# Two adaLN blocks loaded as 16 units of 2 MB, and a fourth late adaLN block, in a DiT layer on eight cores

## The chip, the cores and the metric

The kernel runs on eight cores of one Trainium2 chip. Every core executes the same program on its own copy of the weights and computes 64 of the 512 latent tokens. The metric is the device time in microseconds of the slowest core. The engines and queues that the text names are TensorE (PE), VectorE (DVE), ScalarE (ACT), GpSimd (POOL), SyncE (SP, which here only issues transfers), and the DMA engines behind the queues.

## What is computed

One layer of a diffusion transformer, in float32. `D` is 2048, there are 512 latent tokens and 256 context tokens, heads are 128 wide, and the hidden width of the feed-forward part (FFN) is 5632.

```
mod  = silu(c)     @ w_ada + b_ada      # 6 blocks of 2048: sh1 sc1 gt1 sh2 sc2 gt2
modc = silu(c_ctx) @ w_ada + b_ada      # context: only its first two blocks are used
h  = rms(x)   * g_mix_pre * (1 + sc1)  + sh1
hc = rms(ctx) * g_mix_pre * (1 + csc1) + csh1
p  = h @ w_in     # keys/values A, keys/values B, queries A and B, three conv parts
pc = hc @ w_in[:, :1024]                # keys and values of the context
y  = concat(attention A, windowed attention B, gated conv) @ w_out
x  = x + gt1 * rms(y) * g_mix_post
h2 = rms(x) * g_ffn_pre * (1 + sc2) + sh2
x  = x + gt2 * rms((silu(h2 @ w_gate) * (h2 @ w_up)) @ w_down) * g_ffn_post
```

Keys of group A are normalised per head and multiplied by `k_norm`; latent keys and queries of both groups get a rotary turn with the tables `rope_cos` and `rope_sin`.

## The kernel before

**Units.** All weights are streamed once through SBUF. The stream is a list of units of 128 partitions, most of them 1 MB (rows of 8 KB). `unit_used` counts the units that PE has consumed, in their order; the constants name where each kind begins: units 0 to 31 are the first two blocks of `w_ada` (16 row chunks for `sh1`, then 16 for `sc1`), `U_KV` 4 units of `w_in` for keys and values of group B (1 MB, rows of 2 KB), `U_A` 4 for group A, `U_Q` 16 for the queries (768 KB, rows of 3 KB), `U_C` 16 for the convolution (768 KB), `U_O` 16 for `w_out`, `U_P` 16 for the last block of `w_ada` (`gt2`), `U_G` 96 for gate and up, `U_D` 44 for down.

**Late adaLN blocks.** The three blocks `ADA_BLOCKS = (3, 4, 2)` don't go through PE as units. Each of their 48 chunks of 1 MB ("a" items) is multiplied by its part of silu(c) and added up on DVE (`ada_steps`, L734; `ada_used` counts them) into `acc` or `acc_first`. PE then adds up the 128 partitions: `ada_columns` (L1036) gives a block as columns, and one call of `halves` with `ones` (behind unit `U_O + 1`) gives `gt1` as a row. `ADA_BEFORE` (L63) says how many "a" items stand in the stream ahead of a unit.

**The stream and its slots.** `stream()` (L69) writes the list of items and `rings()` (L91) gives each item a buffer: of the slots that live at that place of the stream (`SLOT_LIVES`, L84) it takes the one assigned longest ago. SP goes through the list in order (issues at L393 and L403); ahead of each issue it waits for the former item of that slot to be used, so one occupied slot holds up all that stands behind it. Until the keys are made there are 9 slots that nothing else uses; six more lie in the tokens' buffer and are free once x is turned, one of them for good.

**The order of PE.** For units 0 to 31 four matmuls each (L998), with the transposes of x (`TURN_X`, L981) between; the two rows are copied and turned (`keep_row`, `turn_rows`, `first_mods`), ACT modulates `xT` (L540, L542) and PE begins with the keys and values of group B: a unit has 32 matmuls at L1020 and 8 at L1025. Group A has 48 matmuls a unit, over all six tiles of tokens. Then come the queries, between which the keys are turned (`turn_keys`, L1077, at the places `PE_KEYS`), the convolution, from its eighth unit on interleaved with attention, `w_out`, the units of `U_P` (with the norm of y and of x between them, L1181 and L1190), and the FFN, which needs `h2_t`.

**Keys.** Behind the last unit of group A, ACT and DVE copy the results to `rawA`; ACT issues nine transfers for the rotary tables, gains and mask (L555), which lie in the space of `xT`; ACT squares the keys, DVE takes the sums, ACT scales them, and POOL applies gain and rotary to group B and then to group A (L353 to L474), after waiting for all nine tables.

Of the kernel before, what the change touches and what calls it, by code (L numbers as in the profile page):

```python
# [12 lines left out]
P = 128  # L13
# [13 lines left out]
CC = 4  # L27
# [8 lines left out]
U_KV = 2 * KC  # L36
# [4 lines left out]
U_P = U_O + KC  # L41
U_G = U_P + KC
# [9 lines left out]
COLS_BANK = (4, 2)  # L52
KT_AT = (0, 6 * BANK)
Q_BANK, C_BANK, Y_BANK, P_BANK, CT_BANK, SUM_BANK, GATE_BANK = 3, 0, 2, 0, 4, 4, 6
# [6 lines left out]
ADA_BLOCKS = (3, 4, 2)  # L61
ADA_END = len(ADA_BLOCKS) * KC
ADA_BEFORE = {U_KV + 1: 4, U_KV + 2: 5, U_KV + 3: 5, U_A: 5, U_A + 1: 6, U_A + 2: 6, U_A + 3: 6, U_Q: 6}  # L63
ADA_BEFORE[U_Q + 2] = ADA_END - sum(ADA_BEFORE.values())

ADA_FIRST, ADA_SECOND = 18, 24


def stream():  # L69

    order, n = [], 0
    for u in range(U_END):
        for _ in range(ADA_BEFORE.get(u, 0)):
# [10 lines left out]
SLOT_LIVES = ([(s, 0, U_END, None) for s in range(9)] + [(9, 0, U_KV, None)] +  # L84
              [(s, U_KV, U_A + 2, "x_used") for s in (14, 16, 17, 18, 19)] + [(11, U_KV, U_END, "x_used")] +
              [(s, U_Q + 2, U_END, "kv_used") for s in (12, 13)] +
              [(9, U_Q + 15, U_END, "ada_first_used")] +
              [(s, U_O + 6, U_END, "attended") for s in (14, 15)] + [(10, U_P + 2, U_END, "gate_used")])


def rings():  # L91
# [4 lines left out]
    lives = [[s, place["w", first] if first else -1, place["w", end], ("life", gate)] for s, first, end, gate in SLOT_LIVES]  # L96
    for n, item in enumerate(STREAM):
        life = min((v for v in lives if n < v[2]), key=lambda v: v[1])
# [9 lines left out]

X_ADA = sum(n for u, n in ADA_BEFORE.items() if u <= U_A + 2)
# [10 lines left out]
TURN_X = [5 + g // 2 for g in range(12)] + [14 + g // 2 for g in range(12)]  # L120
ROWS_AT = 20
PE_KEYS = (13, 5)
# [20 lines left out]
def hybrid_block(nc, a, out):  # L143
# [8 lines left out]
    with ctx:  # L152
# [4 lines left out]
                    [R_X + 40960, R_T, R_T + 8192, R_X + 32768, R_RAWB] + [R_X + 8192 * n for n in range(4)])  # L157
# [5 lines left out]
        row = sb("row", [P, BANK], R_OWN)  # L163
# [12 lines left out]
        cosK = sb("cosK", [P, 4, P], R_T + 16384)  # L176
        sinK = sb("sinK", [P, 4, P], R_T + 18432)
# [188 lines left out]
        def _(sp):  # L366
# [6 lines left out]
            for item in STREAM:  # L373
# [14 lines left out]
                elif n == "attended":  # L388
                    sp.wait_ge(o_done, len(TILES))
                elif n == "gate_used":  # L390
                    sp.wait_ge(g_row, 1)
# [907 lines left out]
```

## Time and profile before

| | |
|---|---|
| median of 3 runs | 953.38 us (951.91 to 958.78) |
| the profiled execution | 960.5 us |
| its span on the slowest core (core 6) | 958.7 us |
| spans of the eight cores | 935.3 to 958.7 us |
| bytes moved by that core | 300.38 MB, mean 313 GB/s |
| PE, DVE, ACT, POOL busy | 72%, 18%, 10%, 3% |

The span runs from the first to the last instruction of one core. The profiled execution lies 7.1 us above the median of the unprofiled ones. Windows give the DMA share (the mean busy share of the 16 DMA engines) and the rate beside it.

### The profile page before, as it was taken

How to read it: one execution, taken by the hardware profiler on the slowest of the kernel's cores; microseconds unless marked ns; L12 is line 12 of the kernel's file. 1: busy time of each engine (PE TensorE's matmuls, PEld its weight loads, DVE VectorE, ACT ScalarE, POOL GpSimd, SP SyncE). 2: the span in 40 equal slices, each digit the busy share in tenths (PEclk: the TensorE clock that was granted, in tenths of full speed). 3: DMA queues.
4: the chain of work that ended last, by engine and by line, in shares of the span. 5: the costliest groups of instructions: out<-in, count | busy, mean ns of one | idle time of the engine just before them, and what ended most of it. 6: DMA issues, size and time to landing. Idle time of an engine off the chain costs nothing.

```text
span 958.7 us, 6521 instructions; the slowest of 8 cores (935.3 to 958.7 us)
## 1 busy us (share of the span) xinstructions
PE 693.2 (72%) x2809; PEld 244.9 (26%) x2809; DVE 172.5 (18%) x194; ACT 100.5 (10%) x161; POOL 28.3 (3%) x39
## 2 busy tenths in 40 slices
PE   2568579999999642999986666666666666666655
PEld 0123023333454221435332111121111222111111
DVE  0012035557444440132121100000000000000001
ACT  2441052000000110223110000000000010000000
POOL 2000001000000005100000000000000000000000
PEclk9987568878878765789999999999999999999998
DMA  8999999999686898897999999999999999999995
GB/s 258 332 340 344 330 327 296 335 323 326 213 259 203 265 307 291 267 342 282 262 346 346 340 334 337 346 345 327 345 343 343 331 334 339 340 339 337 341 338 181
DMA packets 49580, 300.38 MB, mean 313 GB/s; under 512 B 5476, under 2 KB 7440, under 8 KB 20624
## 3 DMA queue, kind: packets, MB, share of 16 engines
q1 hardware_dynamic: 46624, 296.37, 92.4%
q10 hardware_dynamic: 2288, 2.52, 1.2%
q0 software_dynamic: 640, 1.07, 0.5%
q8 instruction: 22, 0.36, 0.1%
q14 instruction: 6, 0.05, 0.0%
HBM read 299.43 MB, written 0.52 MB: 313 GB/s over the span
## 4 chain that ended last, share of the span: by engine, by line
DMA 61%; PE 33%; SPq 2%; ACT 1%; ACTq 1%; DVE 1%; POOL 1%; issue 0%; DVEq 0%
DMA stage<-in_w_up 19%; PE PS L1020 18%; DMA stage<-in_w_ada 14%; DMA stage<-in_w_down 14%; DMA stage<-in_w_gate 10%; PE PS L968 6%; DMA mask<-in_mask 4%; PE PS L1061 3%; PE PS L1138 1%; SPq L393 1%; PE PS L1025 1%; PE PS L1036 1%; PE PS L998 1%; ACTq L555 1%; PE PS L1106 1%; PE PS L1077 0%
## 5 line engine op out<-in xcount | busy, mean ns | idle before, releaser
L968 PE MATMUL PS<-stage,h 128*64 128x512 f32 (+1 forms) x768 | 173.6, 574 | 94.3 <-DMA stage<-in_w_gate 48.7
L1020 PE MATMUL PS<-stage,xT 128*128 128x512 f32 x320 | 173.3, 712 | 3.7 <-ACT xT L542 2.1
L968 PE MATMUL PS<-stage,hid 128*64 128x512 f32 x352 | 88.4, 624 | 47.0 <-DMA stage<-in_w_down 46.9
L968 PEld LDWEIGHTS PS<-stage,h 128*64 128x64 f32 x768 | 47.8, 137 | 217.4 <-DMA stage<-in_w_gate 80.3
L1020 PEld LDWEIGHTS PS<-stage,xT 128*128 128x128 f32 x320 | 71.8, 227 | 103.8 <-issue 100.6
L998 PE MATMUL PS<-stage,silp 128*32 128x512 f32 x256 | 53.8, 928 | 50.9 <-DMA stage<-in_w_ada 50.9
L734 DVE SCALAR_TENSOR_TENSOR acc<-stage,sil,acc 128x2048 f32<-128x2048 f32 x30 | 70.9, 2363 | 45.6 <-DMA stage<-in_w_ada 44.7
L968 PEld LDWEIGHTS PS<-stage,hid 128*64 128x64 f32 x352 | 22.0, 139 | 112.6 <-DMA stage<-in_w_down 81.4
L934 DVE COPY both<-PS 128x1024 f32<-128x1024 f32 (+1 forms) x3 | 3.4, 1134 | 255.7 <-PE PS L968 255.7
L968 PE MATMUL PS<-stage,own 128*64 128x384 f32 x128 | 30.7, 637 | 19.4 <-DMA stage<-in_w_in 18.7
L968 PE MATMUL PS<-stage,silb 128*64 128x512 f32 x128 | 30.9, 604 | 14.3 <-DMA stage<-in_w_ada 14.3
L734 DVE SCALAR_TENSOR_TENSOR acc_first<-stage,sil,acc_first 128x2048 f32<-128x2048 f32 x15 | 35.3, 2351 | 14.3 <-DMA stage<-in_w_ada 13.6
L1061 PE MATMUL PS<-stage,own 128*32 128x512 f32 (+1 forms) x256 | 33.7, 668 | 0.0
L488 ACT ACTIVATE both<-PS 128x1024 f32<-128x1024 f32 (+1 forms) x3 | 2.9, 952 | 256.4 <-PE PS L968 256.4
L968 PE MATMUL PS<-stage,oT 128*64 128x512 f32 x128 | 28.1, 594 | 0.0
L998 PEld LDWEIGHTS PS<-stage,silp 128*32 128x32 f32 x256 | 6.0, 130 | 83.2 <-DMA stage<-in_w_ada 73.2
L903 DVE TENSOR_TENSOR yg<-PS,grow 128x512 f32<-128x512 f32 x4 | 2.6, 686 | 137.0 <-ACT fjunk L653 127.4
L968 PEld LDWEIGHTS PS<-stage,own 128*64 128x64 f32 x128 | 10.6, 171 | 35.1 <-DMA stage<-in_w_in 21.2
L653 ACT ACTIVATE fjunk<-PS 128x512 f32<-128x512 f32 x2 | 1.2, 592 | 166.6 <-PE PS L968 166.6
L981 PEld LDWEIGHTS PS<-ident,xtok 128*128 128x128 f32 x96 | 14.2, 179 | 14.3 <-issue 12.5
L981 PE MATMUL PS<-ident,xtok 128*128 128x128 f32 x96 | 17.8, 345 | 0.0
L763 DVE COPY xT<-PS 128x512 f32<-128x512 f32 x12 | 8.3, 691 | 49.8 <-PE PS L981 49.8
(166 smaller groups left out, 328.9 us busy)
## 6 DMA issues: line engine op xcount, KB each, us to landing
stage<-in_w_ada SPq DMA_DIRECT2D x96, 1024.0 KB, 26.5
stage<-in_w_down SPq DMA_DIRECT2D x44, 1024.0 KB, 33.3
stage<-in_w_gate SPq DMA_DIRECT2D x32, 1024.0 KB, 33.8
stage<-in_w_up SPq DMA_DIRECT2D x32, 1024.0 KB, 33.3
stage<-in_w_in SPq DMA_DIRECT2D x32, 768.0 KB, 20.0
stage<-in_w_out SPq DMA_DIRECT2D x16, 1024.0 KB, 16.0
stage<-in_w_gate SPq DMA_DIRECT2D x16, 768.0 KB, 29.2
stage<-in_w_up SPq DMA_DIRECT2D x16, 768.0 KB, 26.6
```

The costliest lines, as they stand in the source:

```text
L393: load = lambda dst, src: sp.dma_start(dst, src).then_inc(stage_in[s], 16)
L555: ld = lambda dst, src: act.dma_start(dst, src).then_inc(table_in, 16)
L734: nc.vector.scalar_tensor_tensor(s[:], w[:], sil[:, k:k + 1], s[:], ALU.mult, ALU.add)\
L968: last = mm(PS[half_rows(h), bank + b, 0:n], x, w[:, c:c + n], start=start, stop=stop)
L981: last = nc.tensor.transpose(PS[:, 4 + g % 2, P * i:P * i + P], xtok[:, t, n:n + P], ident[:])
L998: last = mm(PS[32 * j:32 * j + 32, b, :], silp[:, k, :], w[:, BANK * j:BANK * j + BANK], start=(k == 0), stop=(k == KC - 1))
L1020: last = mm(PS[:, bank, :], xT[:, k, P * t:P * t + P], w[:, BANK * i:BANK * i + BANK], start=(k == 0), stop=(k == KC - 1))
L1025: last = mm(PS[half_rows(k % 2), EDGE_TILE, :], xT[:, k, WIN - OWN:WIN], w[:, BANK * i:BANK * i + BANK], start=(k < 2), stop=(k >= KC - 2))
L1036: last = mm(PS[:, COLS_BANK[b], q:q + 1], s[:, P * q:P * q + P], ones[:, 0:1], start=True, stop=True)
L1061: last = mm(PS[rows_, C_BANK + b, :], x[part], w[:, BANK * n:BANK * n + BANK], start=(k == 0), stop=(k == KC - 1))
L1106: mm(PS[r:r + m, 4, BANK - w:BANK], q, kT[:, kv, k0:k0 + w], start=True, stop=True)
L1138: last = mm(PS[:, 3, r:r + m], values_of(kv, i, rows_), pt[j % 2][0:rows_, i, r:r + m], start=(i == 0), stop=(i == len(cs) - 1))
```

## The change

1. The first two blocks of `w_ada` lie side by side in a row, so they are loaded together: 16 units of 2 MB with rows of 16 KB, into five buffers `wide0` to `wide4` of 16 KB a partition. PE does eight matmuls a unit; both rows are ready only behind the last unit, and are copied and turned behind it. `TURN_X` names units 2 to 4 and 7 to 9.
2. The slots 0 to 7 lie in the space of `wide0` to `wide3` and each waits for the last unit in its wide buffer; the first item of the stream takes slot 0, which waits for unit 15. The five slots in the tokens' buffer live from `U_KV + 1` to `U_A + 2`. Slots 11, 12, 13 begin at `U_Q + 2`, slot 9 at `U_Q + 3`, slots 8 and 10 at `U_G + 2`.
3. The last block of `w_ada` becomes a fourth late block: 64 "a" items, no units `U_P`, more "a" items ahead of each unit of keys and values, and two ahead of each of the query units 1 to 5. `gt2` is added up by PE as a second row, behind unit `U_O + 2`.
4. The tables are issued as soon as x is turned, into the tokens' buffer. ACT makes all copies of `rawB` and `rawA`. DVE does 56 of its steps before it adds the biases of both column sums; PE waits for these at its first query unit. Gain and rotary of group A move from POOL (and the scaling from ACT) to DVE; POOL does group B alone, and may do so as soon as its copies are made. `PE_KEYS` is (9, 3).

```diff
-U_KV = 2 * KC
+U_KV = KC
-U_P = U_O + KC
-U_G = U_P + KC
+U_G = U_O + KC
-COLS_BANK = (4, 2)
+COLS_BANK = 4
-ADA_BLOCKS = (3, 4, 2)
+ADA_BLOCKS = (3, 4, 2, 5)
-ADA_BEFORE = {U_KV + 1: 4, U_KV + 2: 5, U_KV + 3: 5, U_A: 5, U_A + 1: 6, U_A + 2: 6, U_A + 3: 6, U_Q: 6}
-ADA_BEFORE[U_Q + 2] = ADA_END - sum(ADA_BEFORE.values())
-ADA_FIRST, ADA_SECOND = 18, 24
+ADA_BEFORE = {U_KV + 1: 6, U_KV + 2: 6, U_KV + 3: 5, U_A: 6, U_A + 1: 7, U_A + 2: 8, U_A + 3: 8, U_Q: 8}
+ADA_BEFORE.update({U_Q + n: 2 for n in (1, 2, 3, 4, 5)})
-SLOT_LIVES = ([(s, 0, U_END, None) for s in range(9)] + [(9, 0, U_KV, None)] +
-              [(s, U_KV, U_A + 2, "x_used") for s in (14, 16, 17, 18, 19)] + [(11, U_KV, U_END, "x_used")] +
-              [(s, U_Q + 2, U_END, "kv_used") for s in (12, 13)] +
-              [(9, U_Q + 15, U_END, "ada_first_used")] +
-              [(s, U_O + 6, U_END, "attended") for s in (14, 15)] + [(10, U_P + 2, U_END, "gate_used")])
+WIDE = 5
+WIDE_LAST = [max(u for u in range(U_KV) if u % WIDE == n) for n in range(WIDE)]
+SLOT_LIVES = ([(s, U_KV, U_END, WIDE_LAST[s // 2]) for s in range(8)] +
+              [(s, U_KV + 1, U_A + 2, "x_used") for s in (14, 16, 17, 18, 19)] +
+              [(s, U_Q + 2, U_END, "kv_used") for s in (11, 12, 13)] + [(9, U_Q + 3, U_END, "ada_first_used")] +
+              [(s, U_O + 6, U_END, "attended") for s in (14, 15)] + [(s, U_G + 2, U_END, "gate_used") for s in (8, 10)])
...
+ADA_AT_KEYS = 56
-TURN_X = [5 + g // 2 for g in range(12)] + [14 + g // 2 for g in range(12)]
-ROWS_AT = 20
-PE_KEYS = (13, 5)
+TURN_X = [2 + g // 4 for g in range(12)] + [7 + g // 4 for g in range(12)]
+PE_KEYS = (9, 3)
...
+        wide = [sb(f"wide{n}", [P, 2 * D], R_STAGE + 16384 * n) for n in range(WIDE)]
+        acc_gate = sb("acc_gate", [P, 2048], R_HL + 24576)
...
-        cosK = sb("cosK", [P, 4, P], R_T + 16384)
+        cosK = sb("cosK", [P, 4, P], R_X + 40960)
...
-            for item in STREAM:
+            for u in range(U_KV):
+                n = u % WIDE
+                if u >= WIDE:
+                    sp.wait_ge(unit_used, u - WIDE + 1)
+                if u < TT:
+                    src = a["x"][P * u:P * u + P, :] if u < 4 else a["ctx"][P * (u - 4):P * (u - 4) + P, :]
+                    sp.dma_start(xtok[:, u, :], src).then_inc(x_in[u], 16)
+                sp.dma_start(wide[n][:], v_ada[:, u, 0:2 * D]).then_inc(wide_in[n], 16)
+            for item in STREAM[U_KV:]:
...
+                elif isinstance(n, int):
+                    sp.wait_ge(unit_used, n + 1)
...
             pool.wait_ge(table_in, 16 * N_TABLE)
-            pool.wait_ge(kv_act, 8)
+            pool.wait_ge(kv_act, 6)
...
+            act.wait_ge(x_turned, 4 * TT)
             ld = lambda dst, src: act.dma_start(dst, src).then_inc(table_in, 16)
...
-            keep_row(0)
-            first_mods(0)
-            keep_row(1)
-            first_mods(1)
-            ada_steps(ADA_FIRST)
...
+            keep_rows()
+            first_mods()
+            ada_steps(ADA_AT_KEYS)
+            dve.wait_ge(ada_sum, 2)
+            nc.vector.tensor_tensor(mod2[:].rearrange("p b k -> p (b k)"), PS[:, COLS_BANK, 0:2 * KC], colA[:, 3 * KC:5 * KC],
+                                    ALU.add).then_inc(mod_add, 1)
+            dve.wait_ge(table_in, 16 * N_TABLE)
             dve.wait_ge(ksq, 1)
...
+            ada_steps(2)
+            for h in range(2):
+                raw = rawA[:, :, P * h:P * h + P]
+                normed = nc.vector.tensor_tensor(ks1[:, :, h, :], raw, kss[:, 2, h:12:2].unsqueeze(2).broadcast_to([P, TT, P]),
+                                                 ALU.mult)
...
+            ada_steps(1)
...
+            for h in range(2):
+                nc.vector.tensor_tensor(ks1[:, 0:4, h, :], ks1[:, 0:4, h, :], ks2[:, :, h, :], ALU.add).then_inc(ka_done, 1)
             ada_steps(ADA_END - taken[0])
-            second_mods(1)
...
             for u in range(U_KV):
-                b, k = divmod(u, KC)
-                w = arrived(u)
-                for j in range(4):
-                    last = mm(PS[32 * j:32 * j + 32, b, :], silp[:, k, :], w[:, BANK * j:BANK * j + BANK],
-                              start=(k == 0), stop=(k == KC - 1))
+                pe.wait_ge(wide_in[u % WIDE], 16 * (u // WIDE + 1))
+                for b in range(2):
+                    for j in range(4):
+                        c = D * b + BANK * j
+                        last = mm(PS[32 * j:32 * j + 32, b, :], silp[:, u, :], wide[u % WIDE][:, c:c + BANK],
+                                  start=(u == 0), stop=(u == KC - 1))
                 last.then_inc(unit_used, 1)
...
-                if u == U_A + 1:
-                    for part in range(4):
-                        ada_columns(0, part)
+                if U_A < u < U_A + 3:
+                    ada_columns(u - U_A - 1)
...
-            pe.wait_ge(kv_act, 5)
-            pe.wait_ge(kv_dve, 2)
+            pe.wait_ge(kv_act, 6)
             pe.wait_ge(mod_add, 1)
             for u in range(U_Q, U_C):
...
-                if 4 <= k < 8:
-                    ada_columns(1, k - 4)
...
-                if k == 1:
+                if k in (1, 2):
                     pe.wait_ge(ada_used, ADA_END)
-                    halves(GATE_BANK, ones[:], acc, D, True, True).then_inc(g_row, 1)
+                    halves(GATE_BANK[k - 1], ones[:], (acc_gate, acc)[k - 1], D, True, True).then_inc(g_row, 1)
...
-            for u in range(U_P, U_G):
-                k = u - U_P
-                halves(P_BANK, silb[:, k, :], arrived(u), D, k == 0, k == KC - 1).then_inc(unit_used, 1)
```

## Rows read from the trace of the kernel before

**Rows 1.** The page: the span in 40 slices, DMA share in tenths, rate.

```profile
DMA  8999999999686898897999999999999999999995
GB/s 258 332 340 344 330 327 296 335 323 326 213 259 203 265 307 291 267 342 282 262 346 346 340 334 337 346 345 327 345 343 343 331 334 339 340 339 337 341 338 181
```

**Rows 2.** The page: the chain that ended last, shares by engine.

```profile
DMA 61%; PE 33%; SPq 2%; ACT 1%; ACTq 1%; DVE 1%; POOL 1%; issue 0%; DVEq 0%
```

**Rows 3.** Windows of core 6: each engine's busy us, clock, DMA share, GB/s.

```profile
14.00:131.00 117.00, 72.42 (x361) 21.58 (x361) 12.16 (x31) 28.93 (x31) 0.00 (x0) 0.78 1.00 336
131.00:239.00 108.00, 104.98 (x209) 41.82 (x210) 63.77 (x30) 20.73 (x35) 2.77 (x1) 0.79 0.99 322
239.00:323.00 84.00, 83.68 (x178) 38.06 (x176) 33.71 (x17) 0.87 (x2) 0.00 (x0) 0.79 0.74 232
323.00:402.00 79.00, 39.92 (x182) 19.26 (x182) 17.91 (x15) 9.99 (x22) 17.35 (x18) 0.62 0.89 283
402.00:465.00 63.00, 61.74 (x431) 28.88 (x430) 18.14 (x44) 21.27 (x39) 2.10 (x4) 0.88 0.90 301
560.00:700.00 140.00, 90.24 (x384) 24.66 (x384) 2.45 (x2) 4.09 (x4) 0.00 (x0) 1.00 0.99 339
```

**Rows 4.** The chain that ended last, in order of time: start, length, what.

```profile
96.57 29.79 DMA stage<-in_w_ada
126.41 1.98 PE PS L998 x8
...
132.34 17.83 PE PS L1020 x32
150.18 2.26 PE PS L1025 x8
...
211.97 26.81 PE PS L1020 x48
238.77 1.20 PE PS L1048 x2
239.98 25.43 PE PS L1020 x48
265.40 5.49 PE PS L1036 x32
...
330.84 39.07 DMA mask<-in_mask
...
418.20 1.27 PE PS L1106 x2
```

**Rows 5.** Timeline of DVE around four waits for chunks of 1 MB.

```profile
247.09 2.35 DVE L734 SCALAR_TENSOR_TENSOR acc_first<-stage,sil,acc_first 128x2048 f32<-128x2048 f32 x1 [0.30 <-DMA stage<-in_w_ada]
254.47 2.35 DVE L734 SCALAR_TENSOR_TENSOR acc_first<-stage,sil,acc_first 128x2048 f32<-128x2048 f32 x1 [5.03 <-DMA stage<-in_w_ada]
...
303.21 2.35 DVE L734 SCALAR_TENSOR_TENSOR acc<-stage,sil,acc 128x2048 f32<-128x2048 f32 x1 [8.56 <-DMA stage<-in_w_ada]
307.37 2.35 DVE L734 SCALAR_TENSOR_TENSOR acc<-stage,sil,acc 128x2048 f32<-128x2048 f32 x1 [1.81 <-DMA stage<-in_w_ada]
311.22 2.35 DVE L734 SCALAR_TENSOR_TENSOR acc<-stage,sil,acc 128x2048 f32<-128x2048 f32 x1 [1.50 <-DMA stage<-in_w_ada]
```

**Rows 6.** Timeline of SP's queue, where it resumes behind unit `U_A + 2`.

```profile
297.50 2.09 SPq L393 DMA_DIRECT2D stage<-in_w_ada  x4
```

**Rows 7.** Timeline of PE and DVE: first `w_out` unit, first `U_P` unit, h2.

```profile
461.56 1.94 PE L968 MATMUL PS<-stage,oT 128*64 128x512 f32 x8
467.10 1.89 PE L968 MATMUL PS<-acc,ones 128*64 128x512 f32 x8
492.85 1.89 PE L968 MATMUL PS<-stage,silb 128*64 128x512 f32 x8
507.26 0.69 DVE L922 TENSOR_TENSOR h<-h,mod 128x512 f32<-128x512 f32 x1
```

**Rows 8.** Window of core 4 over the query stage, columns as in rows 3.

```profile
323.00:402.00 79.00, 47.26 (x300) 20.32 (x304) 20.11 (x26) 12.28 (x24) 17.39 (x18) 0.76 0.98 342
```

More of the change, by code:

```diff
@@ L95, in rings @@
     place["w", U_END] = len(STREAM)
-    lives = [[s, place["w", first] if first else -1, place["w", end], ("life", gate)] for s, first, end, gate in SLOT_LIVES]
+    lives = [[s, place["w", first] - 1, place["w", end], ("life", gate)] for s, first, end, gate in SLOT_LIVES]
     for n, item in enumerate(STREAM):
+        if item[0] == "w" and item[1] < U_KV:
+            continue
         life = min((v for v in lives if n < v[2]), key=lambda v: v[1])
@@ L200, in hybrid_block @@
         gprow2 = sb("gprow2", [P, HALF], R_X + 28672)
-        silb = sb("silb", [P, KC, OWN], R_OWN)
-        h2 = sb("h2", [P, KC, OWN], R_T + 16384)
-        both = [sb(f"both{n}", [P, HALF], R_T + 20480 + 4096 * n) for n in range(2)]
-        sg = sb("sg", [P, KC, OWN], R_T + 28672)
-        hid = sb("hid", [P, FFN // P, OWN], R_T + 32768)
-        fjunk = sb("fjunk", [P, HALF], R_T + 44032)
+        h2 = sb("h2", [P, KC, OWN], R_T + 24576)
+        both = [sb(f"both{n}", [P, HALF], R_T + 28672 + 4096 * n) for n in range(2)]
+        hid = sb("hid", [P, FFN // P, OWN], R_T + 36864)
+        sg = sb("sg", [P, KC, OWN], R_X + 40960)
+        fjunk = sb("fjunk", [P, HALF], R_X + 45056)
         at = [R_SMALL]
@@ L261, in hybrid_block @@
         stage_in = [sem(f"stage_in{s}") for s in range(len(stage))]
+        wide_in = [sem(f"wide_in{n}") for n in range(WIDE)]
         table_in = sem("table_in")
@@ L545, in _ @@
             act.wait_ge(unit_used, U_A)
-            for j in (0, 1, 2):
+            for j in range(5):
                 copy_(rawB[:, j, :], PS[:, j, :]).then_inc(kv_act, 1)
@@ L1007, in _ @@
                         turn_x(g)
-                if u == ROWS_AT:
-                    turn_rows(0)
-            turn_rows(1)
+            pe.wait_ge(cols_ready, 2)
+            for b in range(2):
+                pe.wait_ge(row_kept, b + 1)
+                for c in range(4):
+                    last = nc.tensor.transpose(PS[:, 6 + b, P * c:P * c + P], row[:, b, P * c:P * c + P], ident[:])
+                last.then_inc(row_turned, 1)
             def kv_unit(u, tiles, banks):
@@ L1027, in kv_unit, with ada_columns @@
                 last.then_inc(unit_used, 1)
-            def ada_columns(b, part):
-                if part == 0:
-                    pe.wait_ge(ada_used, KC * b + KC)
-                    pe.wait_ge(kv_dve, 4 if b else 2)
+            def ada_columns(b):
+                pe.wait_ge(ada_used, KC * b + KC)
                 s = acc_first if b else acc
-                for q in range(4 * part, 4 * part + 4):
-                    last = mm(PS[:, COLS_BANK[b], q:q + 1], s[:, P * q:P * q + P], ones[:, 0:1], start=True, stop=True)
-                if part == 3:
-                    last.then_inc(ada_sum, 1)
+                for q in range(KC):
+                    last = mm(PS[:, COLS_BANK, KC * b + q:KC * b + q + 1], s[:, P * q:P * q + P], ones[:, 0:1],
+                              start=True, stop=True)
+                last.then_inc(ada_sum, 1)
             for u in range(U_KV, U_A):
@@ L1162, in _ @@
             pe.wait_ge(o_kept, len(TILES))
-            for u in range(U_O, U_P):
+            for u in range(U_O, U_G):
                 k = u - U_O
```

227 lines of the change are left out of this document (91 added, 136 removed).

## The prediction

> **What bounds the kernel now.** I read the slices first, then the chain, then windows by stage, then single waits. The slices show DMA at nine tenths or more and near 340 GB/s for most of the span, with one long dent between the eleventh and the twentieth slice, where the rate falls to 203 to 307 GB/s [rows 1]. The chain agrees: 61% of it is DMA, 33% PE [rows 2]. All bytes have to pass, so the time is the time of the bytes plus the time in which DMA stands idle; the change moves no byte out of the kernel. What counts is therefore idle DMA time, share by share of the windows: 131 to 239 us 108 × 0.01 = 1.1 us, 239 to 323 us 84 × 0.26 = 21.8 us, 323 to 402 us 79 × 0.11 = 8.7 us, 402 to 465 us 63 × 0.10 = 6.3 us, together 37.9 us; ahead of 131 us and in the FFN it is at most 1% [rows 3]. In the first two of these stages PE is the bound (105 of 108 us and 83.7 of 84 us busy): it makes keys and values, and SP, which goes through its list in order, stands behind slots that PE holds. In the third the chain waits 39.1 us for the tables, issued last, behind the stream [rows 4].
>
> **Prices.** A chunk of 1 MB takes 1.049 MB / 339 GB/s = 3.09 us [rows 3], one of 768 KB 2.32 us. Between two chunks of w_ada there lies one w_in unit with 2 KB rows, and they arrive 7.38 us apart (247.09, 254.47) [rows 5]: such a unit takes 7.38 − 3.09 = 4.3 us. When the queue has run dry, SP issues at 297.50 [rows 6] and DVE gets the 1 MB at 303.21 [rows 5], 5.7 us, of which 3.09 are the bytes: a restart costs 2.6 us of issue and latency. PE needs 17.0 + 2.3 = 19.3 us for a unit of group B (17.8 for the first), 26.8 + 1.2 and 25.4 us for the first two of group A, and 5.5 us for the 32 narrow matmuls of a column sum [rows 4].
>
> **The first stage (0 to 131 us).** Same bytes, same queue, 10 MB of buffers in both versions. Rows of 8 KB give 336 GB/s here and 339 GB/s later [rows 3], and 2 KB rows are the slow ones, so 16 KB rows could only add a little; I take no change, with −4 us (at the best slice, 346 GB/s [rows 1]: 39.9 MB take 115 instead of 119 us) and, for want of any row with 16 KB, +4 us as ends. The last unit lands at 126.4 and PE is done with it at 128.4 [rows 4]. Here is the first new hole: every slot of the stream lies in a wide buffer and the first item waits for unit 15, where today the items behind unit 31 take the slots of units 22 to 28 and so stand in the queue already. Idle from 126.4 until 128.4 + 2.6 + 0.4 (a little for the second issue) = 131.4: **5.0 us**. The second copy of a row ahead of the turns costs DVE under 1 us; the wait for the first key unit hides it. The first key unit lands at 131.4 + 4.3 = 135.7; PE began at 132.3 [rows 4], so it is 3.4 us late.
>
> **Keys and values.** The stream now has six, six and five adaLN chunks between these units: it needs 6 × 3.09 + 4.3 = 22.8 us a unit (19.8 with five) where PE needs 19.3. DMA sets the pace with no hole: units of group B arrive at 135.7, 158.5, 181.3, 201.1, the first of group A at 223.9, the second (seven chunks) at 249.9. PE is done with the first at 251.9, with the second at 277.3, with the column sum at 282.8. The third (eight chunks) arrived at 278.9; PE is done with it at 308.2, with the second column sum, new at this place, at 313.7. From the third on only slots 0 to 7 are left, while the list puts eight chunks between two units: going through the list by hand, the eighth chunk (the 46th of all) gets the slot of the third unit. DMA has moved the other seven by 278.9 + 7 × 3.09 = 300.5 and stands until 308.2 + 3.0 = 311.2: **10.7 us**. The fourth unit comes at 311.2 + 3.1 + 4.3 = 318.6, PE waits 4.9 us for it and ends at 344.0 (today 322.7). The 54th chunk waits for that unit in the same way: seven chunks behind the fourth unit end at 340.2, the queue starts again at 347.0: **6.8 us**. DVE takes 2.35 us a chunk [rows 5], under 3.09, so its 64 steps follow DMA.
>
> **Queries to h2.** PE's first query unit waits for DVE's step 56: its chunk lands at 347.0 + 3.1 + 2.3 + 6.2 = 358.6, the step ends at 361. Until the seventh convolution unit DMA then has 22 units of 768 KB and 8 chunks, 75.8 us, back to back: 434.4. The tables have long been there and the 39.1 us wait is gone [rows 4], but PE is now late from the chunks; what is late next is the stream itself. DVE's key work (some 13 passes of about 1 us) and the two or three chunks between them end near 390, ahead of the turn at the tenth query unit (405). DVE's key passes hold chunk slots for some 10 us, with about as much queued in front of them. From the first scores of attention (418.2 [rows 4]) to the first w_out unit (461.6 [rows 7]) PE takes 43.4 us: 436.4 + 43.4 = 479.8; w_out takes 31.3 us [rows 7] and the second row of `ones` 1.9 us: 513.0. From there to h2 15.1 us [rows 7] (less without the U_P units between, I take no gain): the FFN can start at 528.1. Meanwhile DMA can go on to the fourteenth gate unit: 434.4 + 9 × 2.32 + 16 × 3.09 + 14 × 3.09 = 548. The next needs the slot of the first gate unit, free at 530: a cover of 15 us over the norms. Moving the last adaLN block away from behind w_out thus costs nothing; if PE were 30 us later still, 15 us would show. In attention slots come free every 4.8 us against 3.09: today 6.3 us idle there, now about 1.5 us, as DMA comes to it later.
>
> **Sum.** Idle after: 5.0 + 10.7 + 6.8 + 1.5 = 24.0 us, against 37.9: **−14 us**. The profiled execution of 960.5 us would become 946.5; it lies 7.1 us above the median of the runs, so the median goes from 953.4 to **939 us**. A measurement of this kernel tells changes of about 1% (9.5 us) from none: under 943.8 is faster, above 962.9 slower.
>
> A page against this: the Trainium skill, "DMA: Bandwidth & Descriptors", section "Bandwidth", says that larger transfers come nearer to the peak (1 MB 341, 16 MB 425 GB/s alone), with about 358 GB/s for each of two cores that stream from one memory. By 358 the first stage would take 111 us instead of 119, an estimate from that page: 932. The trace has no rows of 16 KB; its best slice of 346 bears out half of that.
>
> **Rivals.**
> - *A. The restarts cost more than 2.6 us.* For: behind the restart of 297.5 the chunks came 4.16 and 3.85 us apart instead of 3.09 [rows 5]. Three restarts, each followed by seven or eight chunks 0.9 us slower, give 20 us; today's two restarts hold some 5 of this. 939 + 15 = **954**, no change. Against: only these two waits show it.
> - *B, the other side: the query stream is slow.* Place: the 29.6 MB from the 54th chunk to the seventh convolution unit, with nothing to hide behind any more. Core 6 moves 283 GB/s there at a share of 0.89 [rows 3], so 318 when busy. If the stage stays at 283, these bytes take 105 instead of 87 us, +17; if DVE's key work between the chunks opens as much idle again (283 × 0.89 = 252 GB/s), 117 us, +30. Between the two, +23: **962**, slower than before. It decides below 29.6 / (87 + 14) = 293 GB/s, where the gain is used up. Against: core 4 moves 342 GB/s in that window [rows 8].
> - *C. PE's clock rises.* With PE no longer busy throughout, the granted clock may leave 0.79 [rows 3]. At 1.0 a unit of group A takes 20 us: the third is done at about 299, when the seven chunks have not yet drained; the two holes shrink from 17.5 to about 3 us: **925**. Against: in the first stage PE is busy 62% at a clock of 0.78 [rows 3].
> - *D. The wide transfers run at 346 to 358 GB/s*: **934**.
> - *E. The change doesn't do what it says*: the 2 MB units move no faster and the hole of 5 us is all they bring; that is within the forecast.
>
> **Chances.** Forecast 0.46 (own range 931 to 948, three quarters of it under 943.8), A 0.17, B 0.12, C 0.12, D 0.08, other 0.05. Faster: 0.34 + 0.12 + 0.08 + 0.02 = 0.56. Within 1%: 0.12 + 0.17 + half of B + 0.01 = 0.36. Slower: 0.08. The range of 921 to 958 leaves out most of B and the ends of C and of the rest.
>
> **What would show it.** Right: SP resumes at about 129, 308 and 344 us, each with DMA idle ahead of it; PE waits 3 us for most key units and 5 us for the fourth of group A; the first query unit waits for DVE until about 360; no wait for the mask; rows of 16 KB at 336 GB/s; no idle DMA from 480 us on. Wrong: PE never waits in group A, a window of 345 to 435 us under 300 GB/s, or an FFN that starts after 548 us.

## The result, and the profile after

On the first chip the changed kernel took 943.87 us (median of 7 runs, 942.41 to 949.13), the kernel before 954.36 us (7 runs, 951.91 to 958.78): ratio 0.9912, 95% interval 0.9889 to 0.9935, 10.5 us less than before at the medians. The forecast was 14 us less. Against the bound that I set (1%), the result lies just inside "no change", and its interval on both sides of that bound. On another chip, below, the same change made the kernel 0.7% slower, so the forecast came true on this chip only. On every chip some executions are slower, with a lower granted clock on the cores of one die; medians and ratios given here leave them out, a ratio can differ a little from the quotient of two medians, and the expectations quote medians over all executions.

The page of the slowest core (5), slices and chain, to be held against [rows 1, 2]:

```profile
span 941.8 us, 6279 instructions; the slowest of 8 cores (923.3 to 941.8 us)
...
DMA  8999969999997579999999999999999999999995
GB/s 257 336 341 345 338 203 316 313 342 337 332 331 268 168 273 318 339 330 342 336 306 311 334 345 346 331 341 341 344 331 344 341 329 345 345 332 342 343 343 198
...
DMA 69%; PE 24%; DVE 3%; SPq 2%; ACT 1%; issue 1%; ACTq 0%; DVEq 0%
```

The long dent has become shorter ones: a new one in the sixth slice (203 GB/s), and one from the thirteenth to the fifteenth, 168 GB/s at its deepest, which the queue of SP below shows to be two holes. From the sixteenth slice to the last but one nothing drops below 306 GB/s. PE's share of the chain fell from 33% to 24%. Windows of core 5, columns as in [rows 3]:

```profile
14.00:131.00 117.00, 65.74 (x349) 20.41 (x353) 10.21 (x23) 28.82 (x30) 0.00 (x0) 0.69 0.95 326
131.00:239.00 108.00, 89.23 (x194) 35.89 (x187) 60.22 (x34) 21.81 (x37) 2.33 (x1) 0.79 0.95 314
239.00:323.00 84.00, 79.05 (x193) 38.19 (x191) 47.44 (x21) 0.59 (x1) 17.34 (x8) 0.77 0.80 270
323.00:402.00 79.00, 38.54 (x100) 15.69 (x100) 51.21 (x38) 6.04 (x10) 0.00 (x0) 0.71 0.92 310
402.00:465.00 63.00, 54.44 (x363) 22.29 (x363) 14.16 (x33) 15.00 (x24) 0.00 (x0) 0.96 1.00 334
```

SP's queue on the same core names the three holes: SP resumes at 132.50, 314.30 and 348.59 us.

```profile
132.50 0.39 SPq L404 DMA_DIRECT2D stage<-in_w_in  x1
...
257.35 1.19 SPq L404 DMA_DIRECT2D stage<-in_w_in  x1
258.58 55.68 SPq L404 DMA_DIRECT2D stage<-in_w_ada  x8
314.30 0.43 SPq L404 DMA_DIRECT2D stage<-in_w_in  x1
314.78 33.77 SPq L404 DMA_DIRECT2D stage<-in_w_ada  x8
348.59 0.43 SPq L404 DMA_DIRECT2D stage<-in_w_in  x1
```

And the chain in order of time, against [rows 4]: the last wide unit takes PE until 132.5, no mask is in it, and `w_out` waits for its own transfer.

```profile
97.48 31.27 DMA wide<-in_w_ada
128.79 3.69 PE PS L975 x16
...
286.89 27.02 PE PS L999 x48
314.30 10.90 DMA stage<-in_w_in
325.25 22.95 PE PS L999 x48
348.22 6.70 DMA stage<-in_w_ada
354.94 2.36 DVE acc L720
...
496.86 28.81 DMA stage<-in_w_out
...
541.07 3.68 PE PS L953 x16
```

One core isn't the kernel, so the stages are compared over all eight. The table is worked out from the windows of each core: idle is (1 − mean share) × length, lost is length × (1 − mean rate / 339 GB/s), in us, before / after.

| stage, us | rate, GB/s | idle | lost |
|---|---|---|---|
| 14 to 120 | 338 / 338 | 0.7 / 1.2 | 0.4 / 0.3 |
| 120 to 140 | 330 / 218 | 0.1 / 5.8 | 0.6 / 7.1 |
| 140 to 240 | 323 / 331 | 1.2 / 1.0 | 4.6 / 2.5 |
| 240 to 323 | 235 / 281 | 22.3 / 15.9 | 25.4 / 14.2 |
| 323 to 402 | 308 / 316 | 5.1 / 5.5 | 7.3 / 5.1 |
| 402 to 470 | 303 / 339 | 1.5 / 0.2 | 7.1 / 0.1 |
| 470 to 560 | 343 / 330 | 0.0 / 0.0 | −1.1 / 2.5 |

In sum 44.3 us were lost before and 31.8 after, 12.5 us fewer, and the mean span of the cores fell by 16.0 us (948.4 to 932.4); of the other 3.5 us, 1.3 lie in 560 to 900 us, and the rest I can't place. By the idle share alone the two kernels differ by only 1.3 us (30.9 and 29.6). The share also counts an engine as busy while it moves packets slowly, so it is the rate that has to be summed. An example, from 402 to 470 us on the slowest core of the kernel before, on the fourth chip below (queue: packets, MB, share of 16 engines):

```profile
q1 hardware_dynamic: 2464, 17.97, 84.1%
q10 hardware_dynamic: 480, 1.57, 10.0%
q0 software_dynamic: 320, 1.05, 6.7%
```

The last two queues bring `xown` and the row tiles `grow` and `gprow`: 2.62 MB take 16.7% of 68 us, 11.4 us, where at 339 GB/s they would take 7.7.

### The profile page after: what moved, and what is told of

The parts are those of the page before. It is cut to its first block, busy times and chain, and to the rows that moved or that the text cites. A ratio compares the mean times of both kernels' runs of the same rounds, so it can differ in the third digit from the quotient of the medians.

```text
span 941.8 us, 6279 instructions; the slowest of 8 cores (923.3 to 941.8 us)
## 1 busy us (share of the span) xinstructions
PE 650.0 (69%) x2689; PEld 233.4 (25%) x2689; DVE 213.5 (23%) x216; ACT 98.7 (10%) x153; POOL 27.8 (3%) x29
## 4 chain that ended last, share of the span: by engine, by line
DMA 69%; PE 24%; DVE 3%; SPq 2%; ACT 1%; issue 1%; ACTq 0%; DVEq 0%
DMA stage<-in_w_up 20%; PE PS L999 15%; DMA stage<-in_w_down 14%; DMA wide<-in_w_ada 11%; DMA stage<-in_w_in 9%; DMA stage<-in_w_gate 7%; DMA stage<-in_w_ada 5%; DMA stage<-in_w_out 3%; PE PS L953 3%; PE PS L1037 1%; PE PS L975 1%; SPq L404 1%; PE PS L1110 1%; DVE acc L720 1%; PE PS L1078 1%
## 5 line engine op out<-in xcount | busy, mean ns | idle before, releaser
L999 PE MATMUL PS<-stage,xT 128*128 128x512 f32 x320 | 169.0, 697 | 25.1 <-DMA stage<-in_w_in 23.4
L953 PE MATMUL PS<-stage,hid 128*64 128x512 f32 x352 | 85.2, 605 | 46.6 <-DMA stage<-in_w_down 46.6
L975 PE MATMUL PS<-wide,silp 128*32 128x512 f32 x256 | 52.9, 971 | 56.2 <-DMA wide<-in_w_ada 56.2
L720 DVE SCALAR_TENSOR_TENSOR acc_gate<-stage,sil,acc_gate 128x2048 f32<-128x2048 f32 x15 | 35.5, 2365 | 34.6 <-DMA stage<-in_w_ada 34.3
L953 PE MATMUL PS<-stage,oT 128*64 128x512 f32 x128 | 31.0, 622 | 7.5 <-DMA stage<-in_w_out 7.5
L975 PEld LDWEIGHTS PS<-wide,silp 128*32 128x32 f32 x256 | 9.1, 148 | 91.2 <-DMA wide<-in_w_ada 60.9
L1037 PE MATMUL PS<-stage,own 128*32 128x512 f32 (+1 forms) x256 | 30.3, 596 | 1.6 <-DMA stage<-in_w_in 1.6
L953 PEld LDWEIGHTS PS<-stage,own 128*64 128x64 f32 x128 | 10.2, 171 | 64.7 <-DMA stage<-in_w_in 36.2
L542 ACT ACTIVATE xT<-xT,modc,gain 128x512 f32<-128x512 f32 x16 | 12.8, 799 | 40.3 <-DVE gain L760 40.3
L966 PE MATMUL PS<-ident,xtok 128*128 128x128 f32 x96 | 14.5, 292 | 3.5 <-ACT xT L479 3.2
```

Source lines behind the costliest of these rows:

```text
L542: nc.scalar.activation(xT[:, k, 0:SEQ], xT[:, k, 0:SEQ], ACT.Identity, bias=modc[:, 0, k:k + 1], scale=gain[:, 0, k:k + 1]).then_inc(h_t, 1)
L720: nc.vector.scalar_tensor_tensor(s[:], w[:], sil[:, k:k + 1], s[:], ALU.mult, ALU.add)\
L953: last = mm(PS[half_rows(h), bank + b, 0:n], x, w[:, c:c + n], start=start, stop=stop)
L966: last = nc.tensor.transpose(PS[:, 4 + g % 2, P * i:P * i + P], xtok[:, t, n:n + P], ident[:])
L975: last = mm(PS[32 * j:32 * j + 32, b, :], silp[:, u, :], wide[u % WIDE][:, c:c + BANK], start=(u == 0), stop=(u == KC - 1))
L999: last = mm(PS[:, bank, :], xT[:, k, P * t:P * t + P], w[:, BANK * i:BANK * i + BANK], start=(k == 0), stop=(k == KC - 1))
```

## The experiments

The experiments ran on three other chips, each beside runs of the kernel before on its own chip; times are compared within one chip. Idle times are means over the cores, as in the table. No experiment ran on the first chip, where the gain was measured, and none takes the fourth late block by itself out of the change. The first four are from a second chip, where the kernel before took 943.35 us. The changed kernel itself was not run there; it stands at a ratio of 1.0066 to the kernel before on the third chip, and "by way of the ratios" below means a comparison with that one, which has a wide error.

**The hole behind the last wide unit, closed.** The first item of the stream takes a slot of the wide buffer that comes free first (unit 11's), not of unit 15's.

```diff
-SLOT_LIVES = ([(s, U_KV, U_END, WIDE_LAST[s // 2]) for s in range(8)] +
+SLOT_LIVES = ([(s, U_KV, U_END, WIDE_LAST[s // 2]) for s in (2, 3, 4, 5, 6, 7, 0, 1)] +
```

> The changed kernel with one list reordered: the first items behind the wide units take the slots that wait for units 11, 12 and 13, and only the seventh and eighth those that wait for unit 15. My theory: DMA stands idle behind the last wide unit on every core (mean 5.8 us between 120 and 140 us in the changed kernel) only because the first item waits for unit 15; with that wait gone the hole closes and the time falls by 5 to 7 us, to 937 to 939 us, with the same rate in the first stage. Rival: the hole is filled but the same idle time comes back as longer holes behind the second, third and fourth unit of group A, since PE sets their length: then the change is under 2 us.

Measured: 943.38 us, ratio 1.0014 (0.998 to 1.0048). Idle in 120 to 140 us: 0.4 us, where the next experiment, with the old order, has 6.1 on the same chip. The slots are indeed the hole. Part of it comes back, though at another place than the rival says: in 140 to 240 us this kernel idles 3.2 us and the next one 0.8. By way of the ratios it is some 5 us faster than the changed kernel. That it was still no faster than the kernel before was the first sign that the chip matters.

**The x slots kept until the queries.**

```diff
-              [(s, U_KV + 1, U_A + 2, "x_used") for s in (14, 16, 17, 18, 19)] +
+              [(s, U_KV + 1, U_Q, "x_used") for s in (14, 16, 17, 18, 19)] +
-X_ADA = sum(n for u, n in ADA_BEFORE.items() if u <= U_A + 2)
+X_ADA = sum(n for u, n in ADA_BEFORE.items() if u <= U_Q)
```

> The changed kernel with the five slots in the tokens' buffer kept until the first query unit instead of the third unit of group A (and the copies to rawA wait for 54 instead of 38 steps of DVE). My theory: the two holes before the 46th and the 54th chunk (mean idle 14.6 us in 280 to 323 us and 5.1 us in 323 to 360 us) come from having eight slots for nine items between two units; with 13 slots they close and the time falls by 13 to 18 us, to 926 to 931 us. Rival: the start of the FFN, which had a cover of some 15 us in the forecast, or the slots of the attention stage take most of it back: then 936 to 942 us, with idle DMA between 440 and 560 us.

Measured: 938.21 us, ratio 0.9954 (0.9931 to 0.9976), short of the 926 to 931 us expected. Idle 0.8 us in 240 to 323 and 0.3 in 323 to 360: both holes of group A are gone. The rival named this time, but not for its reason: in 402 to 560 us there are 0.2 us of idle DMA. Windows 240:323 and 323:360 of its slowest core:

```profile
240.00:323.00 83.00, 75.72 (x214) 36.92 (x213) 54.52 (x24) 0.59 (x1) 11.20 (x8) 0.92 0.99 331
323.00:360.00 37.00, 21.37 (x56) 8.94 (x54) 25.61 (x18) 4.75 (x8) 0.00 (x0) 0.81 0.99 330
```

**Rows of 8 KB.** Each wide unit as two transfers of 1 MB.

```diff
-                sp.dma_start(wide[n][:], v_ada[:, u, 0:2 * D]).then_inc(wide_in[n], 16)
+                for h in range(2):
+                    sp.dma_start(wide[n][:, D * h:D * h + D], v_ada[:, u, D * h:D * h + D]).then_inc(wide_in[n], 16)
...
-                pe.wait_ge(wide_in[u % WIDE], 16 * (u // WIDE + 1))
+                pe.wait_ge(wide_in[u % WIDE], 32 * (u // WIDE + 1))
```

> The changed kernel with each 2 MB unit fetched by two transfers of 1 MB with rows of 8 KB into the same buffer. Nothing else changes. My theory: rows of 16 KB move no faster, since both kernels moved 338 GB/s between 14 and 120 us: time within 2 us of the changed kernel. Rival, from the page on bandwidth: longer rows and larger transfers are faster, so this one loses 3 to 7 us.

Measured: 953.72 us (4 runs), ratio 1.0105 (1.0054 to 1.0156). The rate of 14 to 120 us was 331 GB/s with rows of 8 KB, against 333 and 332 with rows of 16 KB in the two kernels above: 106 us × 2/332 = 0.6 us at most. So the rate does not depend on the length of the rows here. The time is less well explained. It is 10.3 us behind the first experiment, which has the wide rows and no hole, but the two profiled executions lie only 2.7 us apart (955.36 and 952.67), in keeping with their idle times (22 and 19 us over 14 to 560). By way of the ratios it is 4 us behind the changed kernel, with intervals that overlap; that it lies within 2 us, as I expected, is not shown.

**No wide units at all**, with the fourth late block and the early tables kept (the x slots here begin with the first key unit, since no wide buffer lies beside them).

```diff
-U_KV = KC
+U_KV = 2 * KC
-SLOT_LIVES = ([(s, U_KV, U_END, WIDE_LAST[s // 2]) for s in range(8)] +
-              [(s, U_KV + 1, U_A + 2, "x_used") for s in (14, 16, 17, 18, 19)] +
+SLOT_LIVES = ([(s, 0, U_END, None) for s in range(8)] + [(s, 0, U_KV, None) for s in (8, 9)] +
+              [(s, U_KV, U_A + 2, "x_used") for s in (14, 16, 17, 18, 19)] +
...
```

> The changed kernel without its first item: the first two blocks come as 32 units of 1 MB through ten slots, the first row is turned between the units, as in the kernel before; the fourth late block and the early tables stay. My theory: the wide units cost the hole behind the last of them (5.8 us mean) and some 2 us of matmuls there and gave nothing, so without them the time is 5 to 8 us less than the changed kernel, 936 to 939 us. Rival: the wide units carry part of the gain; then this one is slower than the changed kernel by 3 us or more.

Measured: 949.08 us, ratio 1.006 (1.0006 to 1.0113): not the 936 to 939 us expected, and the same ratio as the changed kernel's. Idle 0.6 us in 120 to 140, but 13.5 in 240 to 323, where the kernels of the first and the third experiment have 8.9 and 7.5, and 5.5 in 323 to 360. The hole behind the wide units is traded for a longer one in group A. As the x slots start earlier too, this isn't the wide units' effect alone.

The next four are from a third chip (before 931.49 us).

**The changed kernel again.**

> The changed kernel itself, beside the kernel before, as the measure for the variants. The variants so far ran beside a kernel before of 946 us median, not 954, with PE's granted clock at 0.86 to 0.92 in the keys-and-values stage instead of 0.79. My theory: the gain comes from holes whose length PE sets, so where PE is faster there the gain is smaller: 2 to 8 us, 938 to 944 us. Rival: the gain is the same 10.5 us wherever it runs, 935 us.

Measured: 935.23 us, ratio 1.0066 (1.0015 to 1.0117): a little slower here, so that both theory (a gain of 2 to 8 us) and rival missed. Its own holes are about as on the first chip (6.5 us idle in 120 to 140, 5.3 in 323 to 360), or shorter (8.9 in 240 to 323). What is different must then be the kernel before, of which there is no profile on this chip; one from the fourth chip stands below.

**Both edits** (the first and the second experiment together).

> Both edits of slots at once: first items in the slots of units 11 to 13, and the five slots in the tokens' buffer kept until the first query unit. My theory: holes are independent and nothing takes them back, so this one is the fastest: 5 us under the version with the long-lived slots alone (938), 931 to 935 us, and DMA at 0.98 or more in every window from 14 to 560 us. Rival: with DMA this far ahead PE's chain decides the start of the FFN and DMA waits there: 936 to 940 us, with idle DMA between 440 and 560 us.

Measured: 923.19 us (6 runs), ratio 0.9897 (0.9834 to 0.9961), 12.0 us under the changed kernel on this chip and 8.3 under the one before. Idle: 0.8, 3.8, 0.6 and 1.1 us in 120 to 140, 140 to 240, 240 to 323 and 323 to 360, and over 14 to 560 us 7.5 in all, where the changed kernel has 22.6. That nothing takes the holes back is not so: 3.3 of the 5.7 us won in 120 to 140 come back in 140 to 240 (3.8 against 0.5 us).

**The tables late**: ScalarE's nine issues back behind the copies of `rawA`.

```diff
-            act.wait_ge(x_turned, 4 * TT)
-            ld = lambda dst, src: act.dma_start(dst, src).then_inc(table_in, 16)
...
+            ld = lambda dst, src: act.dma_start(dst, src).then_inc(table_in, 16)
```

> The changed kernel with the nine table transfers issued behind the copies to rawA, as in the kernel before. My theory: they land some 40 us behind their issue at 345 us, DVE waits for them until about 385 us instead of going on at 366, its chunk slots stay occupied, and DMA gets a hole of 10 to 20 us at 370 to 390 us: 8 to 15 us slower than the changed kernel. Rival: the stream has enough items in front and the attention stage has slack: under 3 us.

Measured: 945.95 us, ratio 1.015 (1.0094 to 1.0206), 10.7 us over the changed kernel beside it and inside the 8 to 15 expected; by the ratios alone it would be some 8 us. Where that one idles 0.3 us, 360 to 402 us, this one idles 10.2 us at 264 GB/s. The early tables are worth 8 to 11 us in the changed kernel, where DVE makes the keys between its chunks.

**No wide units, x slots until the queries.** The edit of the fourth experiment with `U_Q` for `U_A + 2`.

> No wide units (32 units of 1 MB as before), with the five slots in the tokens' buffer kept until the first query unit. It tells whether the wide units are of use once the holes in group A are gone. My theory: it has neither the hole behind the last wide unit nor those of group A, so it should equal the version with both slot edits within 3 us. Rival, which the run without wide units (949.6 against 943.9 us with wide units and no hole) speaks for: 2 MB units make the first stage faster or steadier, and this one is 4 us or more behind it.

Measured: 926.60 us, ratio 0.9963 (0.9915 to 1.001), 3.4 us behind the two edits with wide units, between theory (3) and rival (4); the intervals of the two ratios overlap, so no use of the wide units is shown. Its idle time is 5.1 us in 323 to 360, where those have 1.1. The last experiment has the wide units and the x slots' early start, and idles 6.2 us there: this belongs to the early start, not to the rows.

The last four are from a fourth chip (before 943.75 us).

**The kernel before again.**

> The kernel before, unchanged, to have its profile on a chip where the keys and values run at a granted clock other than the .79 of the first profile. Theory (PE paces this stage before, so its holes are as long as PE is slow): if the clock of 140:320 us is .88 or more, DMA stands for 12 us or less in 240:323 where it stood for 22.3 us (mean of the cores) in the first profile. Rival (the holes belong to the list of slots, whatever the clock): again 20 us or more.

Measured: 941.9 us in the profiled execution, its mean idle in 240 to 323 3.1 us, against 22.3 in the first profile. First the windows 140:240 and 240:323 of its slowest core, then a group of its matmuls in 140 to 323 us (count | busy us, mean ns | idle before):

```profile
140.00:240.00 100.00, 92.09 (x220) 37.93 (x219) 59.73 (x28) 13.96 (x24) 1.09 (x1) 0.97 0.99 320
240.00:323.00 83.00, 64.48 (x187) 29.85 (x187) 52.80 (x31) 7.37 (x18) 0.00 (x0) 0.90 0.98 325
```

```profile
L1020 PE MATMUL PS<-stage,xT 128*128 128x512 f32 x312 | 138.9, 605 | 8.1 <-DMA stage<-in_w_in 8.1
```

The same group in the first profile of before:

```profile
L1020 PE MATMUL PS<-stage,xT 128*128 128x512 f32 x309 | 166.0, 708 | 1.7 <-ACT rawB L488 1.7
```

The same matmuls at a granted clock of 0.97 and 0.90 instead of 0.81 and 0.79 take 605 ns instead of 708, and PE now waits 8.1 us for DMA where it waited for none. The stage in which the change won most on the first chip, 240 to 323 us (11.2 us of lost time), had little left to win here: 6.2 us were lost in it before any change, instead of 25.4. The other stages are as on the first chip (5.0, 8.2 and 6.5 us lost in 140 to 240, 323 to 402 and 402 to 470). The theory holds, for one profile at each clock.

**Before and after with PE made slower.** In both kernels useless matmuls stand in seven of the eight key units, 10 in each of group B and 12 in each of group A but the first; they write a bank that nothing reads. The edit of the kernel before; in the changed one the wait is for `kv_act` 6.

```diff
+                if u > U_A:
+                    pe.wait_ge(kv_act, 4)
+                if u != U_A:
+                    for _ in range(10 if u < U_A else 12):
+                        last = mm(PS[:, 5 if u < U_A else Q_BANK, :], xT[:, 0, 0:P], w[:, 0:BANK], start=True, stop=True)
```

> The kernel before with useless narrow matmuls in the keys and values: 10 for each unit of group B, 12 for each of group A from its second on (output unchanged). It asks what a slower PE in this stage costs the kernel before. A matmul of this kind takes about 0.4 us at this clock, so 4 to 5 us a unit, some 50 us in all with a wide error. Theory (PE paces this stage): nearly all of it shows, 25 to 40 us beside the kernel before, as idle DMA between 140 and 360 us. Rival (DMA paces it): under 10 us.

> The changed kernel with the same useless matmuls at the same units. Theory (behind the change group B is paced by the six chunks between its units, which leave PE some 3.5 us a unit, and only group A is paced by PE): it loses 10 to 18 us fewer than the kernel before does by them, so that the changed kernel is faster than the kernel before by 1 to 2% when both are slowed, where on a chip with a faster clock it was 0.7% slower. Rival (the clock has nothing to do with the sign): both lose alike within 4 us, and the ratio of the two stays what it is without the matmuls.

Measured: before 998.88 us (ratio to before 1.0588, 1.0562 to 1.0613), after 985.74 us (1.0439, 1.0411 to 1.0468). The ratio of the two is 1.0439 / 1.0588 = 0.986, with an interval of about 0.982 to 0.990. The useless matmuls of the slowed kernel before:

```profile
L1026 PE MATMUL PS<-stage,xT 128*128 128x512 f32 x152 | 66.4, 592 | 0.0
```

76 of them are 152 instructions, two each, and cost 66.4 us in either kernel. I had written 50, and at 0.4 us each seven units of 4 to 5 us would have been about 30: a useless matmul takes 0.87 us. The kernel before shows 55.1 of the 66.4 us, more than the 25 to 40 expected, and its clock in 140 to 240 us is 1.00. With this load PE paces the stage; some 11 us of slack had to be used up first, in keeping with the 8.1 us for which PE waited for DMA without the load. The sign of the change went where the theory sends it: 1.0066 where PE is quick, 0.9912 on the first chip, 0.986 where PE is slow by hand. More work at a high clock is not the same as a lower clock, and the first of these three is from another chip than the last. The place didn't: 8.7 us a unit is more than the 3.5 us of cover in group B, so both lose 8 us in 140 to 240 alike (8.0 and 8.6 us idle). As the changed kernel itself wasn't run on this chip, what it lost by the matmuls is known only by way of the ratio.

**The x slots from the first key unit**, with both edits.

```diff
-              [(s, U_KV + 1, U_Q, "x_used") for s in (14, 16, 17, 18, 19)] +
+              [(s, U_KV, U_Q, "x_used") for s in (14, 16, 17, 18, 19)] +
```

> The changed kernel with the eight stream slots in the wide buffers' order of release, the five x slots kept for the stream until the queries, and these five in use from the first key unit instead of from the second. In the kernel with the first two edits alone DMA still stood for 3.8 us in 140:240 us (mean of the cores). Theory (in that stretch the list has a slot too few for its third unit): this idle goes, and the kernel is 1.3 to 1.7% faster than the kernel before on a chip where the two edits alone gave 1.0%. Rival (the 3.8 us are PE's, which is the bound for these units, and come back wherever the slots are): 1.0 to 1.2% as without it.

Measured: 934.12 us, ratio 0.9905 (0.9883 to 0.9927). Against the two edits on the third chip, the idle time of 140 to 240 went from 3.8 to 1.6 us, as the theory has it; but in 323 to 360 it went from 1.1 to 6.2, more than was won. The forecast of 1.3 to 1.7% missed; the rival comes near on the time for a reason that it didn't name. The window 323:360 of its slowest core:

```profile
323.00:360.00 37.00, 21.18 (x56) 8.93 (x54) 26.19 (x18) 4.74 (x8) 0.00 (x0) 0.84 0.74 259
```

With either start of these slots the two edits together beat the kernel before by 1.0%, on two chips, and with the later start the changed kernel by 12.0 us on the one where both ran: that is the version to keep.

## Why the prediction came out as it did

- **The wide rows: right.** 338 GB/s before and after in 14 to 120 us on the first chip, 331 against 332 and 333 in the experiment. Rival D is out, and with it the 358 GB/s of the estimate.
- **The first hole: right in place, a term too small.** I took 2.0 us of PE for the last wide unit from a row of eight instructions [rows 4]. A wide unit has twice as many: 3.69 us at L975. SP resumed at 128.7 to 132.5 us, 131.2 on average (forecast about 129). The stage idled 5.7 us more than before and lost 6.5 us more at its rate, where I had 5.0.
- **The pace of group B: right.** Idle 1.0 us in 140 to 240; PE waits for DMA, and the rate is 331 GB/s.
- **The hole behind the third unit of group A: right in place, short in size.** SP resumed at 304.7 to 314.5 us, 310.2 on average (forecast 308.2); on core 5 PE began the fourth unit at 325.25 us (forecast 318.6). In 290 to 315 us the mean idle, from windows of 5 us, is 12.6 us, where I had 10.7.
- **The hole behind the fourth: right.** 335.0 to 348.7 us, mean 342.7 (forecast 344.0), idle 5.1 us in 323 to 360 (forecast 6.8).
- **The mask: right.** It is gone from the chain, and loading the tables late brings 10.2 us of idle DMA back.
- **The first query unit waits for DVE: right.** 18.05 us on core 5 until 366.24 us, on core 0 until 349.99 (forecast 361).
- **Attention: near in sum, and not for my reason.** I had 6.3 us of idle DMA before, from core 6 [rows 3]. Only cores 6 and 7 idle there (shares of 0.90 and 0.87 in 402 to 465 us); the six others stand at 0.99 to 1.01, the mean is 1.7 us. What is gained is rate: 7.1 us lost in 402 to 470 before, 0.1 after, but 3.6 us of it come back in 470 to 560. In the kernel before the loads of `xown`, `grow` and `gprow`, 2.6 MB, pass in that stretch; they now pass later. Net 3.4 us, I had 4.8, which is luck in part.
- **The FFN's start: late, and covered as argued.** 541.07 us on core 5 and 528.1 forecast. DMA's share of 465 to 523 is 1.01 (at 322 GB/s, as the rows for the norms pass there) and of 560 to 700 0.99: the lateness opens no hole.
- **Restarts (rival A): no.** In 315 to 330 us, behind the longest hole, the cores move 319 GB/s on average; chunks 0.9 us slower would be 1.049 MB / 3.99 us = 263.
- **The query stream (rival B): no.** 332 GB/s in 360 to 402 and 339 in 402 to 470, far over the 293 at which it would decide.
- **PE's clock (rival C): no, and the wrong way round.** 0.80 in 140 to 240 after against 0.81 before, 0.78 against 0.82 in 240 to 323. But I asked only what the clock would do in the kernel after. What decides is the clock in the kernel before, 0.81 here and 0.97 on the fourth chip in the same stage.
- **The sum: near, by another measure than mine.** I had summed idle time by DMA's share: 37.9 us before (core 6, from 131 to 465 us), 24.0 after. Over all cores it is 30.9 and 29.6 us, a gain of 1.3 instead of 14. The rate gives 12.5, and stage by stage it comes near: I had −5.0, 1.1, 11.1, 1.9 and 4.8 us for the end of the first stage, group B, group A, the queries and attention, and the table has −6.5, 2.1, 11.2, 2.2 and 3.4 (attention with what came back behind it). So 11.2 of the 12.5 us are rate at the same share, a term that the prediction does not have, and that the sum is right is luck in part. The profiled executions differ by 960.5 − 943.64 = 16.9 us and the medians by 10.5, because I had let both profiled executions lie 7.1 us over their medians, while the one after lies on its median.

The step that failed stands ahead of all these, though it did no harm on the first chip: PE's price of a key unit, 19.3 and 25.4 us [rows 4], was taken as the kernel's, and it was the price at a granted clock of 0.81. With 605 instead of 708 ns a matmul, the kernel before idles 3.1 us in 240 to 323 us, and little is left there to be won. Summed against the steady rate of their own chips (341 and 336 GB/s), over 14 to 560 us, the changed kernel on the third chip loses 29.2 us, 8.0 of them in the hole of its own behind the wide units, and the kernel before on the fourth 23.9: 5.3 us more for the changed one, where the ratio of 1.0066 gives 6. This compares two chips; no chip but the first has a profile of both kernels, so the cause of the change of sign is borne out by these sums and by the useless matmuls, but not shown on the chip where it was measured. My range had room for a slower result, but for another reason (rival B), and rival C looked at the clock in the wrong kernel.

## What to carry to other kernels

Before a stage is relieved, ask what its bound hangs on: a bound that PE sets at a granted clock of 0.81 was nearly gone at 0.97, while the hole that the change brought was there on every chip. And where a ring of buffers is handed from one owner to the next, let the first item take the buffer released first: here one reordered list took the idle DMA behind the wide units from 6.1 to 0.4 us, of which some 2 to 3 us came back in the next stage. Last, count the instructions of a row before its duration is reused for a larger tile.

## What the runs showed of the hardware

**The same kernel meets different clocks and rates.** In the key stage the kernel before had granted clocks of 0.81 and 0.82 (mean of the cores, 140 to 240 and 240 to 323 us) on the first chip, 0.97 and 0.89 on the fourth; its medians on four chips were 954, 943, 931 and 944 us. The steady rate in 560 to 900 us was 336 to 341 GB/s; 1% of it is about 9 us here. A ratio from one chip carries both.

The 0.81 is a level between half (1.2 GHz) and full clock (2.4 GHz), and not a mean of the two: on the first chip all eight cores stand at 0.81 from 200 to 210 us in the kernel before and in the changed one, and on the fourth PE is granted 1.00 in 230 to 240 us on all eight cores of the kernel before. It isn't bound to the first chip either. On the third, cores 6 and 7 of the kernel with both edits stand at 0.81 in 440 to 450 us while the six others are at 1.00. First core 6 of the kernel before on the first chip, then core 6 of that run:

```profile
140.00:240.00 100.00, 98.32 (x200) 38.58 (x198) 60.91 (x28) 11.73 (x21) 2.77 (x1) 0.81 0.99 320
440.00:470.00 30.00, 30.00 (x201) 18.14 (x197) 6.64 (x20) 7.76 (x19) 1.74 (x4) 0.81 1.00 344
```

All seven executions of the changed kernel on the first chip have a mean clock of 0.88 to 0.89, on the third 0.90 to 0.91. So the first chip gave less in all seven; whether that belongs to the chip or to the time of these runs isn't shown.

**PE with gaps was granted less, on one chip.** On the third chip the changed kernel had a mean clock of 0.91 over the span and the kernel before 0.93. On the fourth, in 140 to 240 us and over all cores, the kernel before had 0.97 (PE busy 92 of 100 us), with the useless matmuls 1.00 (98 us), the changed kernel with them 0.96 (95 us), and the version with early x slots, whose PE waits for DMA between the units, 0.87 (80 us). Across chips this doesn't carry: on the first one the kernel before had 0.81 with PE busy 98 of 100 us.

**A core whose neighbour stands moves more.** The window 310:315 of core 0, then of core 1, in the changed kernel:

```profile
310.00:315.00 5.00, 2.77 (x4) 1.22 (x5) 2.18 (x2) 0.00 (x0) 0.00 (x0) 0.50 1.04 429
```

```profile
310.00:315.00 5.00, 5.00 (x33) 4.43 (x31) 0.00 (x0) 0.00 (x0) 0.00 (x0) 0.83 0.31 106
```

429 GB/s beside 106, where both move 338 to 341 when both stream. The Trainium skill, "DMA: Bandwidth & Descriptors", section "Bandwidth", gives 425 GB/s for a core alone (in 16 MB) and about 358 for each of two. This trace comes to the first with a neighbour that still moves 106 GB/s, and with 336 to 341 GB/s stays under the second. So a hole in one core is partly its neighbour's gain. The pairs (cores 0 and 1, 2 and 3, and so on) also end far apart in the changed kernel, by 12.3, 11.9, 10.8 and 11.5 us, where with the x slots kept until the queries they end 4.4 to 5.6 us apart; in the kernel before it was 4.6 to 13.8. Why they drift wasn't tried.
